# Transformer layer with a gathered expert stage: mod rows broadcast through DRAM, backward chunk states first, masks and scores by tile, softmax units moved into the gather loop, and row copies made by TensorE

**Profiler page.** One profiled execution on the slowest core, in us unless ns is written; L12 is line 12 of the kernel. 1 busy time (PEld: TensorE's weight loads), 2 busy tenths in 40 slices (PEclk: granted clock), 3 DMA queues, 4 the chain that ended last, 5 costly groups with the idle time before them and its releaser, 6 DMA issues.

```text
span 1639.5 us, 15687 instructions
## 1 busy us (share of the span) xinstructions
PE 1218.0 (74%) x4608; PEld 437.5 (27%) x4608; DVE 1148.2 (70%) x2634; ACT 697.4 (43%) x1968; POOL 635.0 (39%) x578
## 2 busy tenths in 40 slices
PE   6998897888976777787776666665666666666665
PEld 3675466333322222222221111111111111111110
DVE  6898555878667565676667777777777777777754
ACT  4435422456545333444444344444443444444433
POOL 1442301334433433454434444344444443444440
PEclk9999899898998899989998667677776777676775
DMA  8961124999999999999999999999999999999994
GB/s 346 359 221 67 39 104 149 384 426 412 422 359 407 383 392 410 426 427 426 427 426 427 427 427 427 427 426 428 427 426 427 427 426 426 427 426 427 427 426 165
DMA packets 90373, 608.93 MB, mean 371 GB/s; under 512 B 10384, under 2 KB 10640, under 8 KB 21296
## 3 DMA queue, kind: packets, MB, share of 16 engines
q0 software_dynamic: 74880, 545.29, 79.9%
q1 hardware_dynamic: 15408, 62.65, 10.3%
HBM read 600.04 MB, written 2.10 MB: 367 GB/s over the span
## 4 chain that ended last, share of the span: by engine, by line
DMA 55%; PE 19%; DVE 18%; ACT 4%; issue 3%; POOL 1%; SPq 0%; ACTq 0%; DVEq 0%; POOLq 0%
DMA arena<-in_uv,arena 53%; PE ps L1232 8%; DVE arena L1648 6%; DVE arena L1333 3%; PE ps L1140 2%; PE ps L894 2%; PE ps L1164 1%; ACT arena L788 1%; POOL arena L562 1%; ACT arena L781 1%; DMA arena<-in_wout 1%; PE ps L1028 1%; PE ps L1179 1%; DMA arena<-in_x 1%; ACT arena L777 1%
## 5 line engine op out<-in xcount | busy, mean ns | idle before, releaser
L1232 PE MATMUL ps<-arena 128*64 128x512 f32 x2048 | 716.3, 798 | 372.2 <-ACT arena L788 370.3
L562 POOL DMA_INDIRECT arena<-in_uv,arena x512 | 567.1, 1108 | 839.5 <-PE ps L1232 732.1
L1648 DVE CUSTOM_DVE_ANT_0 arena<-arena 128x1024 f32<-128x1024 f32 x512 | 625.0, 1226 | 372.6 <-DMA arena<-in_uv,arena 369.9
L777 ACT ACTIVATE arena<-arena 128x1 f32<-128x1 f32 x512 | 103.5, 202 | 682.6 <-DVE arena L1648 679.3
L1232 PEld LDWEIGHTS ps<-arena 128*64 128x64 f32 x2048 | 126.1, 163 | 826.2 <-ACT arena L788 766.2
L788 ACT ACTIVATE arena<-arena 128x64 f32<-128x64 f32 x512 | 178.0, 348 | 47.8 <-ACT arena L781 0.7
L781 ACT ACTIVATE arena<-arena 128x1 f32<-128x1 f32 x512 | 150.7, 294 | 18.6
L1179 PE MATMUL ps<-arena 128*128 128x384 f32 x256 | 122.2, 566 | 0.0
L1140 PE MATMUL ps<-arena 128*128 128x512 f32 x128 | 67.5, 628 | 0.7 <-DMA arena<-in_wout 0.7
L1333 DVE CUSTOM_DVE_ANT_0 arena<-arena 128x1024 f32<-128x1024 f32 x48 | 66.8, 1446 | 1.7 <-DMA arena<-in_ada 1.6
L1179 PEld LDWEIGHTS ps<-arena 128*128 128x128 f32 x256 | 41.3, 200 | 96.4 <-issue 94.4
(11 more groups left out here) (226 smaller groups left out, 1175.5 us busy)
## 6 DMA issues: line engine op xcount, KB each, us to landing
arena<-in_ada SPq DMA_DIRECT2D x16, 1024.0 KB, 6.0
arena<-in_wpq SPq DMA_DIRECT2D x32, 512.0 KB, 7.7
arena<-in_win SPq DMA_DIRECT2D x18, 512.0 KB, 7.0
arena<-in_ada POOLq DMA_DIRECT2D x8, 1024.0 KB, 9.3
arena<-in_uv,arena POOLq DMA_INDIRECT x512, 22.1
arena<-in_wout SPq DMA_DIRECT2D x1, 4096.0 KB, 13.6
arena<-in_x SPq DMA_DIRECT2D x7, 512.0 KB, 8.2
arena<-arena SPq DMA_DIRECT2D x14, 256.0 KB, 11.6
```

What stands on the lines that cost most here:

```text
L562: g.indirect_dma_start(ring[slot], None, uv_d, bass.IndirectOffsetOnAxis(ap=eidx[:, n % 4, c, j:j + 1], axis=0),).then_inc(rows_in[slot], 16)
L777: tell(a.activation(agelu[:, n % 4, j, c:c + 1], adot[:, n % 4, j, c:c + 1], ACT.Gelu), gelu_done)
L1232: last = mm(ps[half * HALF:(half + 1) * HALF, 2 * (t % 2) + c], dg[:, m % 4], rows[:, D + half * 512:D + (half + 1) * 512], start=(n % PH ...
L1648: v.tensor_tensor_reduce(out=rows, in0=rows, in1=twice[t][:, c], scale=1.0, scalar=0.0, op0=ALU.mult, op1=ALU.add, accum_out=adot[:, n % 4 ...
```

**Old kernel.**

- median of 3 runs: 1640.62 us (1638.64 to 1640.78)
- profiled execution, its own time: 1641.28 us, span 1639.5 us
- busy share: PE, DVE, ACT, POOL: 74%, 70%, 43%, 39%
- chain that ended last: DMA 55%, PE 19%, DVE 18%, ACT 4%
- DMA, all: 608.93 MB, mean 371 GB/s
- DMA queue of the gathers (q0): 74880 packets, 545.29 MB, 79.9% of 16 engines
- DMA queue of all other transfers (q1): 15408 packets, 62.65 MB, 10.3% of 16 engines

**Reference program.**

```python
mod = silu(c) @ w_ada + b_ada;  sh1, sc1, gt1, sh2, sc2, gt2 = split(mod, 6)
h = rmsnorm(x, g_pre_mix) * (1 + sc1) + sh1
y = token_mixer(h)      # 4 softmax heads (512x512 scores) beside 4 heads of gated linear
                        # attention in both directions (chunks of 64), one output projection
x = x + gt1 * rmsnorm(y, g_post_mix)
h = rmsnorm(x, g_pre_ffn) * (1 + sc2) + sh2
# peer: 8 retrieval heads, top 16 of 128^2 experts for each token and head
u = expert_u[eidx]; a = einsum('phkd,pd->phk', u, h)
w = gates * gelu(a)
y = einsum('phk,phkd->pd', w, expert_v[eidx])
x = x + gt2 * rmsnorm(y, g_post_ffn)
```

**Modification.** Vectors of `mod`: they were spread over the partitions by eight matmuls with ones against diagonals made by VectorE and copied out by ScalarE. Now one transpose turns them into rows, which are stored to a DRAM tensor and read back with a broadcast. Linear attention: the backward states are computed first, their key rows are kept whole (no zeroed halves), masks and chunk scores go tile by tile, and the first output tile needs only the states that it uses. Softmax units 4 to 7 are moved behind tile 0's way, the last parts of them into the first loop steps. `wout` is loaded earlier, in two halves, and the regions of some buffers change for it. The tables of the loop are shifted by four steps or so. The rows of h2 for tiles 1 to 3 and the residuals of all four tiles are no longer copied by DMA: TensorE multiplies them with a doubled fold matrix or the identity into PSUM banks 2 and 3, and ScalarE copies them out (`repeat_rows`, `move_rows`, `copy_repeat`, `copy_moved`). The three copies of tile 0 stay with the DMA.

```diff
@@ -68,9 +68,13 @@
 UNITS = NT * PH
 HALF = P // 2
 TILE0_QUERIES = 5
-BURST_FROM = {2: 0, 3: 14, 4: 28, 5: 42}
-OUT_AT = {1: [2 + 3 * i // 2 for i in range(16)], 2: [39 + i for i in range(16)], 3: [57 + i for i in range(16)]}
+BURST_FROM = {2: 4, 3: 18, 4: 32, 5: 46}
+KEY_ORDER = (2, 3, 0, 1)
+OUT_AT = {1: [8 + 17 * i // 15 for i in range(16)], 2: [43 + i for i in range(16)],
+          3: [61 + 2 * i // 3 for i in range(16)]}
 QUERY_AT = [[87 + i // 2 if h == 0 else 80 + 16 * h + i for i in range(16)] for h in range(PH)]
+REPEAT_AT = {(1, 0): 74, (1, 1): 78, (2, 0): 88, (2, 1): 92, (3, 0): 96, (3, 1): 100}
+MOVE_AT = {104 + 4 * t: t for t in range(NT)}
 STAGES = 13
 LINKS = 2 * (STAGES - 1)
 
...
         gtmp = at(O_END, 3, SEQ)
-        kdec = at(O_W, 4, 2, 512)
+        kdec = at(O_UP, 4, 512)
         state = [at(o, 7 * DV) for o in O_STATE]
         att = [at(O_QG, GLA_H, 512), at(O_LAT, GLA_H, 512)]
         gsq = at(O_PAD, SEQ)
         gmix = [at(O_KROPE - SEQ, SEQ), krgT]
-        col_diag = at(O_E + 5 * D, 4, 512)
+        mod_rows = at(O_PAD, P)[0:32]
+        kept_rows = nc.dram_tensor("kept_rows", (32, P), f32).ap()
         bcast = at(O_BC, 3, D)
         wout = at(O_W, KD, D)
 
@@ -421,13 +431,24 @@
                     sp.wait_ge(query_done, done)
                 sp.dma_start(wq[b], wpq_d[i // 2 % PH, i % 2]).then_inc(wq_in[b], 16)
 
+            sp.wait_ge(mod_rows_ready, 1)
+            sp.dma_start(kept_rows, mod_rows).then_inc(rows_kept, 16)
+            sp.wait_ge(rows_kept, 16)
+            for v in range(3):
+                row = kept_rows[KD * v:KD * (v + 1)].rearrange("j p -> (j p)")
+                sp.dma_start(bcast[:, v], row.partition_broadcast(P)).then_inc(bc_in, 16)
+            for half in range(2):
+                row = kept_rows[3 * KD + 4 * half:3 * KD + 4 * half + 4].rearrange("j p -> (j p)")
+                sp.dma_start(gain[half * HALF:(half + 1) * HALF], row.partition_broadcast(HALF)).then_inc(bc_in, 16)
+            sp.wait_ge(kdec_ready, 8)
+            sp.wait_ge(qdec_ready, 8)
+            for part in range(2):
+                sp.dma_start(wout[:, 4 * part:4 * part + 4], wout_d[:, 4 * part:4 * part + 4]).then_inc(wout_in[part], 16)
             sp.wait_ge(kd_done, 4)
-            sp.wait_ge(qdec_ready, 8)
-            for i in range(3):
+            for i in range(2):
                 load_query(i)
-            sp.wait_ge(ds_done, 4)
-            sp.wait_ge(o_done, 4)
-            sp.dma_start(wout, wout_d).then_inc(wout_in, 16)
+            sp.wait_ge(att_done, NT)
+            load_query(2)
 
             def reload_x(t):
                 sp.dma_start(resid[t], x_d[t * P:(t + 1) * P, :]).then_inc(x_back[t], 16)
@@ -435,35 +456,11 @@
             def copy_beside(t):
 
                 sp.wait_ge(h2_ready, t + 1)
-                if t == 0:
-                    sp.wait_ge(o_done, 8)
                 for kk in range(2):
-                    sp.dma_start(twice[t][kk * HALF:(kk + 1) * HALF, 0], h2[t][0:HALF]).then_inc(copied[t], 16)
+                    sp.dma_start(twice[t][kk * HALF:(kk + 1) * HALF, 0], h2[t][0:HALF]).then_inc(copied, 16)
                 sp.wait_ge(h2T_done, t + 1)
-                sp.wait_ge(copied[t], 32)
-                sp.dma_start(twice[t][0:HALF, 1], h2[t][HALF:P]).then_inc(copied[t], 16)
-
-            def copy_away(t):
-
-                sp.wait_ge(h2_ready, t + 1)
-                for c in range(2):
-                    for kk in range(2):
-                        sp.dma_start(twice[t][kk * HALF:(kk + 1) * HALF, c],
-                                     h2[t][c * HALF:(c + 1) * HALF]).then_inc(copied[t], 16)
-
-            def move_x(t):
-
-                if t:
-                    sp.wait_ge(moved, 64 * t)
-                else:
-                    sp.wait_ge(h2_ready, NT)
-                    sp.wait_ge(h2T_done, NT)
-                    sp.wait_ge(copied[3], 64)
-                for half in range(2):
-                    for c in range(2):
-                        sp.dma_start(xs[t][half * HALF:(half + 1) * HALF, c],
-                                     resid[t][c * HALF:(c + 1) * HALF,
-                                              half * 512:(half + 1) * 512]).then_inc(moved, 16)
+                sp.wait_ge(copied, 32)
+                sp.dma_start(twice[t][0:HALF, 1], h2[t][HALF:P]).then_inc(copied, 16)
 
             copy_beside(0)
             for i in range(3, 5):
@@ -476,18 +473,8 @@
                     sp.wait_ge(o_done, 16)
                     reload_x(2)
                     reload_x(3)
-                    copy_away(1)
-            load_query(14)
-            load_query(15)
-            copy_beside(2)
-            load_query(16)
-            load_query(17)
-            sp.wait_ge(y_done, NT)
-            copy_away(3)
-            for i in range(18, 4 * PH):
+            for i in range(14, 4 * PH):
                 load_query(i)
-                if i < 22:
-                    move_x(i - 18)
             for t in range(NT):
                 sp.wait_ge(out_ready, t + 1)
                 for half in range(2):
@@ -672,16 +656,10 @@
                 dst = (qn[:, u] if u < 4 else qr[:, u - 4] if u < 6 else kn[:, u - 8] if u < 12 else vm[:, u - 12])
                 tell(a.activation(dst, ps[:, u % 4], ACT.Copy), up_act)
                 if u == 5:
-                    for w in range(8):
-                        act.wait_ge(bc_done, w + 1)
-                        if w < 6:
-                            tell(a.activation(bcast[:, w // 2, (w % 2) * 512:(w % 2 + 1) * 512], ps[:, 4 + w % 4],
-                                              ACT.Copy), bc_evac)
-                        else:
-                            rows = slice((w - 6) * HALF, (w - 5) * HALF)
-                            tell(a.activation(gain[rows], ps[rows, 4 + w % 4], ACT.Copy), bc_evac)
-                if u in (1, 3, 8, 11):
-                    decays((1, 3, 8, 11).index(u))
+                    act.wait_ge(mods_turned, 1)
+                    tell(a.activation(mod_rows, ps[0:32, 4, 0:P], ACT.Copy), mod_rows_ready)
+                if u in (1, 3, 5, 9):
+                    decays((1, 3, 5, 9).index(u))
 
             scale = (NOPE + ROPE) ** -0.5
 
             def copy_keys(i):
-                act.wait_ge(kd_done, i + 1)
-                tell(a.activation(kdec[0:64, i, 0], ps[0:64, 4 + i], ACT.Copy), kd_act)
-
-            softmax(0)
-            softmax(1)
-            act.wait_ge(zeros2, 8)
+                act.wait_ge(kd_done, KEY_ORDER.index(i) + 1)
+                tell(a.activation(kdec[:, i], ps[:, 4 + i], ACT.Copy), kd_act)
+
+            copy_keys(2)
             copy_keys(0)
-            copy_keys(1)
-            softmax(2)
-            softmax(3)
-            copy_probT(0)
-            copy_probT(1)
-            copy_keys(2)
-            copy_probT(2)
-            copy_keys(3)
-            copy_probT(3)
+            for n in range(4):
+                softmax(n)
+            for n in range(4):
+                copy_probT(n)
             act.wait_ge(o_done, 4)
-            tell(a.activation(mixT[:, 0:MLA_H, 0:P], ps[:, 6].rearrange("p (h q) -> p h q", h=MLA_H), ACT.Copy), o_evac)
+            tell(a.activation(mixT[:, 0:MLA_H, 0:P], ps[:, 1].rearrange("p (h q) -> p h q", h=MLA_H), ACT.Copy), o_evac)
 
...
@@ -791,12 +764,21 @@
 
                 act.wait_ge(rows_summed, (t + 1) * PH * GATHERS)
                 if t == 0:
-                    act.wait_ge(moved, 64 * NT)
+                    act.wait_ge(moved, NT)
                 else:
                     act.wait_ge(out_ready, t)
                 for c in range(2):
                     tell(a.activation(spare[:, c], ps[:, 2 * (t % 2) + c], ACT.Square, accum_out=ssh[:, t, c:c + 1]),
                          squares_ready)
+
+            def copy_repeat(t, half):
+
+                act.wait_ge(repeated, 2 * (t - 1) + half + 1)
+                tell(a.activation(twice[t][:, :, half * 512:(half + 1) * 512], ps[:, 2:4], ACT.Copy), repeat_evac)
+
+            def copy_moved(t):
+                act.wait_ge(moved, t + 1)
+                tell(a.activation(xs[t], ps[:, 2:4], ACT.Copy), move_evac)
 
             def root_sums(t):
                 act.wait_ge(squares_summed, t + 1)
@@ -816,6 +798,15 @@
                 elif step == 13:
                     copy_values(n)
                     copy_values(n + 1)
+                if m == 3:
+                    copy_values(4)
+                    copy_values(5)
+                elif m == 4:
+                    copy_probT(6)
+                    copy_probT(7)
+                elif m == 7:
+                    copy_values(6)
+                    copy_values(7)
                 for t in range(1, NT):
                     after = m - OUT_AT[t][-1]
                     if after == 3:
@@ -824,21 +815,20 @@
                         square_x(t)
                     elif after == 14:
                         copy_h2T(t)
```

(306 more changed lines are left out.)

39 lines of the change are left out of this document (17 added, 22 removed).

**Outcome.** Change in run time: -2.7%.

The changed kernel takes 1595.84 us (median of 4 runs, 1594.29 to 1597.5) beside 1640.7 us: a ratio of 0.9726, 95% interval 0.9707 to 0.9744, or 44.9 us less. The forecast of 1608 us in 1592 to 1622 holds the time; the forecast gain was 32.5 us. The first two places to look are the moment of the first gather and the rate of the DMA engines behind it.

The account below looks back on a forecast made before the run. The prediction took the kernel to be bound by its DMA engines from 290 us on. Head 24.5 us, less 4 us given back, plus 12 us of loop copies made 32.5 us, so about 1608 us, range 1592 to 1622.

Parts of the forecast that it names:

- an earlier start of the expert loop: Head, up to the first gather at 274.87 us: 24.5 us freed, 4 us taken back, 20.5 us in all.
- fewer copied bytes: Loop: eleven copies of 256 KB and sixteen of 128 KB leave the queues, 5.0 MB at 427 GB/s, 12 us.
- What bounds the kernel: From 290 us on: DMA engines, share 0.99 to 1.01; time is the first gather's moment plus the bytes behind it.
- That the relays themselves cost nothing: Loop: the TensorE and ScalarE work replacing the copies falls into stretches bound by DMA and costs nothing.
- The strongest way to the other side: Crowded first part of loop: added matmuls and evacuations delay slots, DMA runs dry, about 1646 us; chance of slower 0.04.
- Broadcast of the mod rows through DRAM: Head: the eight broadcast matmuls, in the chain with 6.5 us, go; 6.5 us gained.
- States, masks and wout: Head, before the first output tile: wout's load cost some 4 us; backward states first and masks by tile, some 7 us.
- Turns and values of units 4 to 7 off tile 0's way: Head: 3.6 us of values and about as much for the turns leave tile 0's way, 7 us gained.
- Given back before the first slot is free: Between tile 0's steps or ahead of the first dot product: three masks and units 4 to 7's work cost 4 us.

**Why the prediction was right, and which of its terms were mis-sized.**

The prediction took the kernel to be bound by its DMA engines and forecast 20.5 us from an earlier start of the expert loop and 12 us from fewer copied bytes, 32.5 us in all. The gain was 44.9 us. The start gave less than forecast and the copies much more; the time of 1595.84 us still lies in the range, near its lower end, because the range was wide enough for a term missed by 19 us.

**The main cause of the gain is that TensorE took the row copies from the DMA queues: 31 of 44.9 us.** These relays are matmuls into PSUM and ScalarE copies out of it, in place of DMA copies into 64 partitions of SBUF. With only them put into the kernel before it took 1610.18 us, 31.0 us less; with only the relays undone in the changed kernel it took 1626.77 us, 30.9 us more. The earlier first gather, all else of the head and the shifted tables are worth the other 14.4 us (each figure to some 3 or 4 us).

**What bounds the kernel: right.** The prediction said that the time is the moment of the first gather plus the bytes behind it. From the eighth to the last gather the kernel before needed 1308 us (294.65 to 1602.6) and the changed one with the relays undone 1308 us (279.36 to 1587.48); with the relays it was 1280 us in the old frame (294.39 to 1574.38) and 1278 us in the change (278.56 to 1556.38). So the head moves the start of the loop, and the relays shorten it by 28 to 30 us, with either head. The last stretch, from the last gather to the end, is alike: 36.9 and 36.6 us.

**The copies in the loop: their bytes were priced right, and a larger cost was left out.** The prediction priced 5.0 MB at 427 GB/s, 12 us; measured are 31 us. The bytes alone are what it said: when the same 5.0 MB went in transfers of 128 partitions, they cost 13.1 us. The other 18 us come from the height of the transfers. In transfers into 64 partitions, from SBUF or from DRAM alike (1626.77 and 1626.94 us), they slow the DMA engines: 384 GB/s in the stretch of 500 to 600 us in place of 425 GB/s, at a busy share of 1.02 in both. The queues' own lines, of the stretch from 300 to 1540 us (packets, MB, time of the packets as a share of 16 engines), tell whose packets became slower. First with 64 partitions:

```profile
q0 software_dynamic: 68543, 499.14, 96.7%
q1 hardware_dynamic: 6768, 20.19, 4.4%
```

and with 128 partitions:

```profile
q0 software_dynamic: 69520, 506.24, 96.9%
q1 hardware_dynamic: 6624, 20.19, 4.0%
```

and in the change, with the relays:

```profile
q0 software_dynamic: 70209, 511.33, 97.9%
q1 hardware_dynamic: 4608, 15.21, 3.0%
```

Of 1240 us, the gathers (q0) took 96.7% for 499.14 MB, 2.402 us per MB, with the half-height copies beside them, and 2.374 us per MB without: 0.028 x 499 = 14 us. The other queue (q1) took 54.6 us in place of 49.6 us for the same 20.19 MB: 5 us. (The shares are rounded to 0.1%, about 1 us.) So 19 us are there in the packets' times, beside 18 us in the kernels' times, and some three quarters of them are paid by the gathers that ran beside the copies, not by the copies. Number and size of the transfers changed with the height (27 and 14), but a single transfer of 256 KB shows the same: 378 GB/s over the 10 us behind it with 64 partitions, 423 GB/s with 128. The Trainium skill, page SBUF — State Buffer, section "Door 1: The DMA port swizzle", says that the rate of a DMA goes with how many of 16 SBUF ports its partitions reach, and that 64 adjacent partitions reach eight of them. The traces agree for copies into SBUF, and do not for the output stores: while two stores that read 64 partitions each went to DRAM, the rate was 421 GB/s, against 427 before them. By the page's figure for 64 partitions, 218 GB/s, 5.0 MB would be an estimated 23 us; the measured 31 us are more, and the packets' times divide them into about 17 us of the copies' own (the share of the other queue is 4.4% of 1240 us with them and 3.0% without) and 14 us of the gathers. That it is the ports which clog was not seen in a trace; shown is only that the height decides, for copies into SBUF.

**That the relays themselves cost nothing: right, as far as the runs can tell.** They added 24 matmuls of 641 ns, 32 of 592 ns and ten evacuations of 1005 ns, some 34 us on TensorE and 10 us on ScalarE, between 478 and 591 us. TensorE's busy time in 500 to 600 us rose from 72.4 to 90.0 us while the DMA share stayed full (1.02 and 1.01) and the rate rose from 394 to 426 GB/s. The strongest way to the other side, that this work would delay the slots and let the DMA engines run dry in the crowded first part of the loop, did not happen. The relays do not even run there: in 290 to 400 us TensorE's busy time rose from 95.5 to 99.7 us of 110, with the last parts of units 4 to 7 and the shifted tables in it, and the rate from 405 to 412 GB/s.

**The head: the time of the first gather was near, its terms were not.** Forecast was a first gather 24.5 us earlier less 4 us given back; measured is a first gather 23.7 us earlier, and an eighth gather 16.1 us earlier. That 24.5 came so near is luck: one term gave 6.6 us more than forecast and another 8.2 us less. What follows is read from the chains of waits of the two kernels; of these terms only the load of wout was also measured in a kernel of its own. After the change (start us, us, what):

```profile
165.41 1.98 PE ps L982 x4
167.40 6.88 PE ps L986 x16
...
174.95 1.97 PE ps L1029 x16
...
201.92 6.87 PE ps L1132 x16
...
210.31 7.08 PE ps L1132 x16
...
232.13 6.11 PE ps L1156 x32
```

- Broadcast of the mod rows through DRAM: forecast 6.5 us, the time of the second half of the broadcast matmuls, which stood in the chain; measured 13.1 us (the section of scores and chunk states began at 188.02 us before and begins at 174.95 us). The broadcasts stood ahead of the rotations and the key products in TensorE's order and waited for VectorE's diagonals, so they held back 1.7 us of rotations and 4.9 us of key products too, which now run earlier. The timeline before shows the wait of 6.55 us in front of them:

```profile
165.37 6.51 PE L976 MATMUL ps<-arena 128*128 128x512 f32 x8 [6.55 <-DVE arena L1447]
```

- States, masks and wout: forecast 4 + 7 = 11 us, measured 12.8 us (the projection of tile 0 began at 227.76 us and begins at 201.92 us, 25.8 us earlier, of which 13.1 us are from above). Of this the early load of wout is small, as forecast: with it put back late the kernel took 1598.83 us, 3.0 us more, although the load stood with 13.6 us in the old chain.
- Turns and values of units 4 to 7 off tile 0's way: forecast 7 us, measured -1.2 us. The projection of tile 0 got 0.7 us shorter, but from its end to the first query matmul it is 14.7 us where it was 12.8 us (217.4 to 232.13 us, before 243.95 to 256.75 us). The prediction had put the turns at about 3.6 us, where the old chain shows 1.75 us, so with 3.6 us of values only 5.3 us could go. And their time was not free to take: before, tile 0's two norms ran on VectorE beside the values and the matmuls behind them. Now the chain waits for the norms themselves and for 3.4 us of masks of tiles 2 and 3 between them, which the prediction named but booked elsewhere. From the first query matmul to the first gather it took another 0.9 us more. 13.07 + 12.77 + 0.71 - 1.93 - 0.88 = 23.74 us.
- Given back before the first slot is free: forecast 4 us, measured 7.6 us. The scores of units 4 to 7 and the row maxima stand in the chain ahead of the first dot product (271.76 us), and the turns of units 4 and 5 between it and the first sum of value rows (L1223), which gives the first slot back:

```profile
253.64 2.98 PE ps L1001 x4
256.63 1.44 PE ps L1007 x4
...
263.48 1.72 PE ps L1001 x4
265.20 1.11 PE ps L1007 x4
266.31 0.68 DVE arena L1496
...
271.31 1.98 PE ps L1013 x8
...
276.30 1.97 PE ps L1223 x4
```

L1001 and L1007 are scores, L1496 the row maximum, L1013 the turn of the probabilities. The seven early gathers had all been issued by 260.3 us. They were served by about 275 us, and the DMA engines then had nothing to do until the eighth. The stretch just before the eighth gather, after the change and then before it (us, busy of PE, PEld, DVE, ACT, POOL, granted clock, DMA share, GB/s):

```profile
275.00:278.50 3.50, 2.20 (x5) 0.59 (x6) 3.29 (x11) 1.90 (x7) 0.00 (x0) 0.50 0.00 0
```

```profile
290.00:294.50 4.50, 2.10 (x5) 0.50 (x6) 4.36 (x13) 0.84 (x3) 0.00 (x0) 0.50 1.02 427
```

So the DMA engines did run dry, for 3.5 us, but here, ahead of the first slot given back; the chain shows the work of units 4 to 7 in front of that moment, and the relays come some 200 us later.

**What to carry to other kernels.**

In a loop bound by DMA, price each transfer by the share of the engines' time that it takes from the others, not by its bytes: look for stretches where the DMA share is full and the rate is below the best one (394 beside 427 GB/s here), and see what was issued there. Copies into 64 partitions of SBUF cost 30.9 us here where the same bytes at full height cost 13.1 us, a factor of 2.4; if a layout change needs half height, matmuls with an identity or a fold matrix can do it while TensorE has room. Work that is moved off the way to the first gather is worth what it frees only if it doesn't land in front of the release of the first slot: here 7.6 of 23.7 us were lost again.

**What the runs showed of the hardware beyond what was expected.**

- Half-height DMA copies into SBUF (64 partitions, 128 or 256 KB each, rows of 2 and 4 KB) cost 31 us for 5.0 MB beside gathers, from SBUF and from DRAM alike; at full height 13 to 14 us. The busy share of the engines hides it: 1.02 in both, with 384 and 425 GB/s.
- Stores to DRAM that read 64 partitions of SBUF do not show this: 421 GB/s in the 10 us behind two of them of 256 KB each, where one copy of 256 KB into 64 partitions left 378 GB/s. Why the two differ was not looked into.
- The slowing falls mainly on the packets of the other queue: 2.402 us per MB for the gathers beside such copies over the loop, 2.374 without.
- SBUF to SBUF transfers of full height cost no more than those from DRAM, within the intervals: 1609.92 and 1608.95 us. One stretch of 20 us (500 to 520 us, two copies of 512 KB) fell to 389 GB/s with the source in SBUF and stayed at 426 GB/s with the source in DRAM; why was not looked into.
